# Moving the block sums of x, and the mixers' buffers that share their place, to the bottom of the on-chip memory

### What does this kernel compute?

```python
def swiglu(x, w_gate, w_up, w_down):
    return (jax.nn.silu(x @ w_gate) * (x @ w_up)) @ w_down

for i in range(DEPTH):                       # DEPTH = 2, D_FF = 2816
    x = x + 0.5 * swiglu(rms_norm(x, ffn1_norm[i]), ...)
    x = x + (even_mixer if i % 2 == 0 else odd_mixer)(rms_norm(x, mix_norm[i]), ...)
    x = x + 0.5 * swiglu(rms_norm(x, ffn2_norm[i]), ...)
```

### Which lines change?

`xu_hi` and `xu_lo` (24,576 bytes per partition together) are given the lowest addresses. All that was below them moves up by 24,576 bytes: xt, xs, the weight rings, a_hi and a_lo, and gu, gw_hi and gw_lo, the last of which now ends where xu_lo ended. In the mixers, `bdr_lo`, `xc_hi`, `xc_lo`, `xr_pad`, `xc`, a gelu row, `ra`, `ri`, `hh`, `row_3`, and `isc`, `c_pad1` to `c_pad3`, the `cv` rows and `ki_hi`, `ki_lo` lie in the same low 24,576 bytes; `bdr_hi`, `causal`, `top8`, `wi` and `c_pad0` stay in the upper part.

```diff
+        low = top[0]
+        xu_hi = sb("xu_hi", [P, PAIRS, 3 * TH], F32R)
+        xu_lo = sb("xu_lo", [P, PAIRS, 3 * TH], F32R)
+        low_top = top[0]
         xt = sb("xt", [P, KT * T])
         xs_hi = sb("xs_hi", [P, KT, T], F32R)
         xs_lo = sb("xs_lo", [P, KT, T], F32R)
...
         gu = sb("gu", [P, 11, PIECE])
         gw_hi = sb("gw_hi", [P, 7, PIECE], F32R)
         gw_lo = sb("gw_lo", [P, 7, PIECE], F32R)
-        xu_hi = sb("xu_hi", [P, PAIRS, 3 * TH], F32R)
-        xu_lo = sb("xu_lo", [P, PAIRS, 3 * TH], F32R)
         ffn_top = top[0]
...
         bdr_hi = sb("bdr_hi", [P, 2, 4, P], F32R)
+        even_top = top[0]
+        top[0] = low
         bdr_lo = sb("bdr_lo", [P, 2, 4, P], F32R)
         xc_hi = sb("xc_hi", [P, T], F32R)
...
-        even_top = top[0]
+        assert top[0] <= low_top
...
         top[0] = shared
         causal = sb("causal", [P, P])[:, :]
-        isc = sb("isc", [P, P * (2 + 3 + 4)])[:, :]
         top8 = sb("top8", [P, 8])[:, :]
         wi = sb("wi", [P, TT * HEADS])[:, :]
+        c_pad = [sb("c_pad0", [P, T + DW_TAPS - 1])[:, :]]
+        odd_top = top[0]
+        top[0] = low
+        isc = sb("isc", [P, P * (2 + 3 + 4)])[:, :]
         relu = [probs[:, 0, :], probs[:, 1, :]]
-        c_pad = [sb(f"c_pad{j}", [P, T + DW_TAPS - 1])[:, :] for j in range(4)]
+        c_pad += [sb(f"c_pad{j}", [P, T + DW_TAPS - 1])[:, :] for j in range(1, 4)]
         cv = [sb(f"cv{j}", [P, T])[:, :] for j in range(4)]
...
-        odd_top = top[0]
+        assert top[0] <= low_top
```

### What did one profiled run look like?

How to read it: one execution, slowest core, us unless ns; L and a number is a source line. 1 busy time by engine, 2 the same in 40 slices (tenths; PEclk the granted TensorE clock), 3 DMA queues, 4 the chain that set the end, 5 groups by cost and what they waited for, 6 DMA issues and landing times.

```text
span 1914.7 us, 31429 instructions
## 1 busy us (share of the span) xinstructions
PE 1881.3 (98%) x11902; PEld 1670.6 (87%) x11902; DVE 1462.1 (76%) x2330; ACT 1021.4 (53%) x1640; POOL 193.8 (10%) x251
## 2 busy tenths in 40 slices
PE   7999999999999999999999999999999999999999
PEld 6899899888779899998889989877778789898997
DVE  8878587577779788597877859756989878687684
ACT  7546254477776355364645526455456766364451
POOL 1311010000001011010011101011111001011010
PEclk9999999999999999999999999999999999999999
DMA  7667662211136565563465646176765376565441
GB/s 241 152 199 188 168 166 64 99 67 67 60 111 179 164 171 144 148 172 113 130 169 152 154 141 179 45 165 160 168 151 133 79 202 168 158 178 160 132 115 66
DMA packets 94789, 271.66 MB, mean 142 GB/s; under 512 B 10504, under 2 KB 10760, under 8 KB 94640
## 3 DMA queue, kind: packets, MB, share of 16 engines
q1 hardware_dynamic: 63456, 201.22, 31.0%
q0 software_dynamic: 29232, 64.50, 19.5%
q10 hardware_dynamic: 1952, 3.93, 1.1%
HBM read 223.07 MB, written 2.77 MB: 118 GB/s over the span
## 4 chain that ended last, share of the span: by engine, by line
PE 85%; DVE 9%; ACT 3%; issue 2%; DMA 0%; DVEq 0%; ACTq 0%
PE ps_unit L797 13%; PE ps_unit L799 12%; PE ps_unit L798 12%; PE ps_y L861 6%; PE ps_y L863 6%; PE ps_y L862 6%; PE ps_s L861 4%; PE ps_s L863 4%; PE ps_s L862 4%; PE ps_t L861 4%; PE ps_t L863 3%; PE ps_t L862 3%; PE ps_s L797 1%; DVE cv L2453 1%; PE ps_s L798 1%
## 5 line engine op out<-in xcount | busy, mean ns | idle before, releaser
L1398 ACT ACTIVATE gw_hi<-gu 128x512 fp32r<-128x512 f32 (+1 forms) x400 | 318.8, 799 | 150.5 <-PE ps_s L863 69.4
L1932 DVE TENSOR_TENSOR gw_lo<-gu,gw_hi 128x512 fp32r<-128x512 f32 (+1 forms) x400 | 354.6, 901 | 48.8 <-ACT gw_hi L1398 36.2
L797 PE MATMUL ps_unit<-a_hi,w_hi 128*128 128x512 f32 x892 | 351.5, 394 | 5.5 <-DVE w_lo L1860 2.8
L798 PE MATMUL ps_unit<-a_lo,w_hi 128*128 128x512 f32 x892 | 348.1, 390 | 0.0
L799 PE MATMUL ps_unit<-a_hi,w_lo 128*128 128x512 f32 x845 | 329.4, 390 | 0.0
L1333 ACT ACTIVATE w_hi<-raw 128x1024 fp32r<-128x1024 f32 (+1 forms) x125 | 125.3, 1003 | 305.2 <-PE ps_unit L799 301.6
L797 PEld LDWEIGHTS ps_unit<-a_hi,w_hi 128*128 128x128 f32 x892 | 167.9, 188 | 44.1 <-DVE w_lo L1860 5.1
L2065 DVE TENSOR_TENSOR t<-ps_unit,half 128x512 f32<-128x512 f32 x96 | 66.3, 691 | 173.0 <-PE ps_unit L799 172.6
L798 PEld LDWEIGHTS ps_unit<-a_lo,w_hi 128*128 128x128 f32 x892 | 167.9, 188 | 33.1
L799 PEld LDWEIGHTS ps_unit<-a_hi,w_lo 128*128 128x128 f32 x845 | 158.9, 188 | 33.8
L863 PE MATMUL ps_y<-xu_hi,gw_lo 128*128 128x256 f32 x640 | 180.3, 282 | 0.0
(11 more groups left out here) (322 smaller groups left out, 4660.4 us busy)
## 6 DMA issues: line engine op xcount, KB each, us to landing
gu<-gu_stream_dram SPq DMA_DIRECT2D x176, 512.0 KB, 5.1
raw<-w_stream_dram SPq DMA_DIRECT2D x136, 512.0 KB, 3.3
gu<-gu_stream_dram SPq DMA_DIRECT2D x80, 256.0 KB, 3.0
gu<-gu_stream_dram POOLq DMA_DIRECT2D x80, 256.0 KB, 4.1
gu<-gu POOLq DMA_DIRECT2D x80, 256.0 KB, 3.3
w_lo<-raw POOLq DMA_DIRECT2D x28, 512.0 KB, 4.9
raw<-w_stream_dram SPq DMA_DIRECT2D x32, 384.0 KB, 3.5
w_lo_3rd<-raw POOLq DMA_DIRECT2D x15, 512.0 KB, 5.2
```

The source lines that it names most:

```text
L797: pe.matmul(ps, lhs_hi, rhs_hi, start=first, stop=False)
L798: pe.matmul(ps, lhs_hi, rhs_lo, start=False, stop=False)
L1398: act.activation(gw_hi[:, w, :], src, ACT.Copy).then_inc(gw_hi_done, 1)
L1932: dve.tensor_tensor(gw_lo[:, w, :], src, gw_hi[:, w, :].bitcast(F32), ALU.subtract).then_inc(gw_lo_done, 1)
```

### What were the times without the change?

| what | value |
|---|---|
| time, median of 3 | 1916.53 us (1915.03 to 1917.29) |
| the profiled execution | 1916.47 us, span 1914.7 us |
| TensorE matmul busy | 1881.3 us (98%) |
| VectorE, ScalarE, GpSimd busy | 1462.1, 1021.4, 193.8 us |
| granted TensorE clock | 0.998 of full speed |
| chain of waits that ended last | TensorE 85%, VectorE 9%, ScalarE 3% |

### What happened to the run time?

The kernel needs nearly the same time, 0.23% more.

| what | before | after |
|---|---|---|
| time, median of 10 | 1916.18 us (1915.03 to 1917.60) | 1920.74 us (1919.62 to 1921.06) |
| span of the profiled execution | 1914.7 us | 1917.8 us |
| TensorE matmul busy | 1881.3 us | 1884.5 us |
| VectorE, ScalarE busy | 1462.1, 1021.4 us | 1461.9, 1021.1 us |
| granted TensorE clock | 0.998 | 0.998 |

The ratio of after to before is 1.0023, with a 95% interval of 1.0015 to 1.0031: the change made the kernel slower by about 4.6 us. The profiled execution of after took 1919.62 us, the fastest of its ten, so the two traces show 3.1 us of it.

What follows compares the result with a forecast made beforehand. TensorE was taken to bound the kernel, busy 248.93 of 250 us; about 12 us won on the block sums, with nothing counted for weights or mixers, took 1916.5 to 1904.5 us, range 1898 to 1917.5.

Steps and rivals of the forecast that it cites:

- the price: Matmuls on the block sums: 4 to 5 ns more each than on xs, 2,880 matmuls, 11.5 to 14.4 us of TensorE time.
- the gain: Block sums at the bottom stream as xs does, so most of their extra time is won, about 12 us.
- the place: Block sums lie behind gw_lo, xs low in the memory; this was taken to cause the 118 against 114 ns.
- No price for weights: Weight buffers move up 24 KB at no cost, since gw_lo, higher than gw_hi, took 277 ns against 278.
- The strongest way to the other side: Top 24 KB slow for any reader, gw_lo products paying 5 ns: near 1916, or about 1928 us; slower had chance 0.11.
- The mixers' moved buffers: In the mixers, few matmuls and short vector work on moved buffers, counted as nothing.

### Why was the prediction wrong?

The main cause of the outcome: a matmul of 256 columns in this kernel has no fixed rate. With the streamed operand and the weights 192 bytes apart modulo 256, a stretch of them runs at 113.3 or at 117.8 ns each, by how it was entered, and keeps that rate until something disturbs it. The second and third groups of hidden tiles are entered from the down projection at 117.8 ns. Before the change, the slower matmuls on the block sums (offset 0, 120 ns) were the disturbance: the first product on them, the third of the group, brought the products on xs to 113.3 ns. The change gave the block sums the offset of xs, took the disturbance away with the price, and left all eight later groups at 117.8 ns to their end. The number that shows it: with all addresses as after the change, one extra matmul of 64 columns at the entry of each of these groups brings all eight to 113.3 ns and the kernel to 1898.8 us, 22 us below the 1920.7 us of the change.

Point by point:

- That TensorE sets the end and that only a rate can change was right (the stretch from 950 to 1200 us that was read for it lies in the third network, not in the fourth, which changes nothing here). Its busy time grew by 3.2 us and the span by 3.1, with the clock at 0.998 in both and the other engines' busy times within 0.6 us.
- That the matmuls on the block sums paid a price for their address was right, and so was its size of 4 to 5 ns against xs: the means in the later groups were 119.0 and 114.4 ns. In the first groups, where the stretch is entered at the fast rate, the move did take it away: 113.3 ns for all, and 2.8 us over the four networks.
- The step that failed is the gain: "if the block sums at the bottom stream as xs does, most of it is won, about 12 us". They do stream as xs does, but xs did not keep its 113 to 114 ns. In the later groups the block sums went from 119.0 ns to 117.8, and xs from 114.4 to 117.8: eight groups cost 6.8 us, where most of the 12 us should have been won. The rate of xs was read as a property of xs, while it was in part the work of the slow matmuls between.
- The reading of the price as one of the place ("behind gw_lo against low in the memory") was wrong. With the block sums still at the top and only 192 bytes further on, the kernel took 1919.8 us with the rates of the change in every group; with 64 bytes, 1921.5 us. What differs is the offset of the streamed operand from the weights modulo 256 bytes, which the change altered from 0 to 192 because the block sums fell on another multiple of 64.
- "No price for weights" was right for this change, as they and xs moved by the same 24,576 bytes, a multiple of 256. It was right for the wrong reason: with the weights moved by 64 bytes against xs and the block sums, the kernel took 1938.0 us, the products at 118.7 ns in the first groups and 120.0 in the later ones.
- The strongest way to the other side was put down to weight loads at the top of the memory. The loss came, but through the persistence of a rate. The sign of it could be seen in the trace before: each later group began with 24 matmuls on xs at 117.8 ns, ahead of any on xu, where the prediction had read one place deep in a group, and means over all.
- The mixers' moved buffers were counted as nothing, and no run shows an effect of them. The stretch with the second mixer was 1.0 us shorter after the change, but with the block sums alone moved by 64 bytes, and no buffer of a mixer, it was 1.5 us shorter (378.7 against 377.2).

The Trainium skill, in "TensorE: Matmul & The Clock Gate", section "Back-to-back issue gap", gives N/2.4 + 2.5 ns for the isolated gap of a matmul of N columns at full clock, which for 256 columns makes an estimate of 109.2 ns by that page. The traces here show 113.3 ns at best and about 120 where it was slowest, with a weight load ahead of each matmul; the page adds in the same section that the spacing in a stream is set by the load and the matmul both.

### What carries over to other kernels?

A mean time for a group of matmuls can be the mixture of two rates; before a price is put on it, read the starts at the entry of each stretch and see whether the same instructions change their rate on the way. When buffers are moved, keep the distance between streamed operand and weights modulo 256 bytes in mind, which is what counted here, and time the possible offsets, since a pad of 64 bytes moved this kernel by up to 17 us (1920.7 to 1938.0). And a slow part may be what keeps its neighbours fast: where it is removed, look for what takes over its effect, here a matmul of 64 columns, which made the kernel 0.9% faster than before.

### What did the runs show of the hardware that was not expected?

The pitch of matmuls of 256 float32 columns with a 128x128 weight load each, by the offset of the streamed operand from the weights modulo 256 bytes. The offset is worked out from the addresses, the pitch is the mean over each product of twelve matmuls:

| offset | pitch | where seen |
|---|---|---|
| 192 | 113.3 ns, or 117.8 ns if the stretch was entered so | xs before, xs and xu after, xu at the top with 192 bytes added, xs with the block sums at the bottom off by 64 bytes |
| 0 | 120.0 ns once settled, 118.4 ns just behind fast ones | xu before |
| 64 | 117.7 to 118.2 ns | xu at the top with 64 bytes added |
| 128 | 118.1 to 119.2 ns (120.4 for the first such product of a later group); 120.0 ns in the later groups when xs has it too | xu at the bottom off by 64 bytes; xs and xu with the weights moved |

That the distance counts, and not the address alone, is seen at offset 192: xs reached 113.3 ns at 128 modulo 256 with the weights at 192, and at 0 with the weights at 64. With xs at 128 and the weights at 0 it did not.

That 256 bytes is the period, and not 128 or 512, rests on two pairs. Offsets 64 and 192, equal modulo 128, gave different pitches in the first groups (117.8 and 113.3 ns). And xu at the top with 192 bytes added (28,864 from gw_hi, 192 modulo 512) behaved as xs does (448 modulo 512). The weight pieces and the slices of the streamed operands all start at multiples of 512 bytes within their buffers, so one offset holds for each buffer.

The two rates at offset 192 differ by 4.5 ns in 113.3, at the same granted clock. A stretch kept its rate over some 650 matmuls. An extra matmul of 2, 32, 64, 128, 192 or 512 columns, or two of 128, switched it to the fast rate within six matmuls, one of 320 columns did not; each width but 64 was tried in one group alone.

No extra instruction is needed for either rate. The last product of each group stands apart, behind six matmuls of the down projection and in most groups a wait for VectorE. It streams xs at offset 192 in both kernels, yet it settled at 117.8 ns in eleven of the twelve groups before the change, and after it in three, at 113.3 in the other nine. The first and the last start of this product in the second group of the first network, before and then after, 1.37 and 1.34 us apart:

```profile
190.62 0.36 PE L861 MATMUL ps_t<-xs_hi,gw_hi 128*128 128x256 f32 x1 [0.56 <-DVE t L1994]
...
191.99 0.28 PE L863 MATMUL ps_t<-xs_hi,gw_lo 128*128 128x256 f32 x1
```

```profile
191.19 0.36 PE L868 MATMUL ps_t<-xs_hi,gw_hi 128*128 128x256 f32 x1 [0.57 <-DVE t L2001]
...
192.53 0.28 PE L870 MATMUL ps_t<-xs_hi,gw_lo 128*128 128x256 f32 x1
```

After the change this product followed a wait of 0.37 to 0.38 us in the first groups of the last three networks; it settled once at 117.8 ns and twice at 113.3. What at the entry decides is open. What inside the engine makes the offsets and the two rates differ, no run here shows: that weight loads and streamed reads meet in time is only a conjecture.
